# Prompt attention: ScalarE copies a half unit of the compression out of PSUM ahead of the turned probabilities

### Which function is being tuned?

```python
def compress(rows, pe, w1, w2, k_norm):
    ...
    seg = rows[:, :n_seg * CMP_STRIDE].reshape(B, n_seg, CMP_STRIDE, 2, A_KV, A_DH)
    w1r = w1.reshape(2, 2, CMP_STRIDE, A_DH, CMP_HID)
    per = jnp.einsum('bnjcgd,cxjdh->bnxcgh', seg, w1r)      # first layer: half units "x"
    hid = per[:, :-1, 0] + per[:, 1:, 1] + bias[:, None, :]
    ...

def nsa_combine(q, tq, o_cmp, idx, k_sel, v_sel, kw, vw, pw, g):
    ...
    p = masked_softmax(s, ...)                               # scores, exp, divide
    o_sel = jnp.einsum('tgam,tgmd->tgad', p, v_sel...)
    s = jnp.einsum('tgad,sgd->tgas', qg, kw) * scale
    p = masked_softmax(s, wmask[:, None, None, :])
    o_win = jnp.einsum('tgas,sgd->tgad', p, vw)
    ...
```

### What does the change do?

At even duos from 2 on, ScalarE's two copies of the half unit stand in front of the copy of duo d-1's turned probabilities, no longer behind it; likewise at the end of the loop. Nothing else is changed: the same instructions, on the same engines, with the same waits.

```diff
                 for g2 in range(2):
                     s_.activation(prob[:, d % 2, g2, 0:(qt + 1) * P], pS[:, d % 2, g2, 0:(qt + 1) * P], ACT.Exp, bias=nmx[:, d, g2:g2 + 1],
                                   accum_out=rs[:, d, g2:g2 + 1]).then_inc(p_ready, 1)
+                if d >= 2 and d % 2 == 0:
+                    hidden_split(nc, act, B, pH, 4 + d // 2 - 1)
                 if d >= 1:
                     copied(d - 1)
-                if d >= 2 and d % 2 == 0:
-                    hidden_split(nc, act, B, pH, 4 + d // 2 - 1)
+            hidden_split(nc, act, B, pH, 4 + ND // 2 - 1)
             copied(ND - 1)
-            hidden_split(nc, act, B, pH, 4 + ND // 2 - 1)
```

### What did one profiled run look like?

How to read it: one execution, slowest core, us unless ns; L and a number is a source line. 1 busy time by engine, 2 the same in 40 slices (tenths; PEclk the granted TensorE clock), 3 DMA queues, 4 the chain that set the end, 5 groups by cost and what they waited for, 6 DMA issues and landing times. The chain is left out here.

```text
span 2192.4 us, 37673 instructions
## 1 busy us (share of the span) xinstructions
PE 1996.6 (91%) x14849; PEld 1701.7 (78%) x14849; DVE 839.5 (38%) x1688; ACT 708.1 (32%) x1392; POOL 128.6 (6%) x244
## 2 busy tenths in 40 slices
PE   7999999999999699978999976999997699999998
PEld 7999999999999455566666644556554599989998
DVE  6233236423333344335344333554455322242332
ACT  6323222333333222213444441433333221232222
POOL 0000000000000101100000001122111011100000
PEclk9999999999999788878999997999998899999999
DMA  5552233333332424243343436788874822223320
GB/s 193 165 188 78 80 98 111 101 99 106 102 104 74 161 89 166 108 151 102 129 145 130 136 129 235 258 296 307 316 287 155 291 90 77 83 87 109 104 71 22
DMA packets 154354, 314.17 MB, mean 143 GB/s; under 512 B 18877, under 2 KB 68414, under 8 KB 151234
## 3 DMA queue, kind: packets, MB, share of 16 engines
q1 hardware_dynamic: 141208, 273.73, 37.2%
q0 software_dynamic: 11520, 37.76, 4.9%
q10 hardware_dynamic: 1450, 0.27, 0.1%
HBM read 279.70 MB, written 40.26 MB: 146 GB/s over the span
## 5 line engine op out<-in xcount | busy, mean ns | idle before, releaser
L257 PE MATMUL mm<-x_hi,w_hi 128*128 128x288 f32 x1696 | 368.8, 299 | 14.4 <-DVE w_lo L388 14.4
L257 PE MATMUL mm<-x_hi,w_lo 128*128 128x288 f32 x1696 | 364.6, 297 | 0.0
L257 PE MATMUL mm<-x_lo,w_hi 128*128 128x288 f32 x1696 | 364.2, 296 | 0.0
L257 PEld LDWEIGHTS mm<-x_hi,w_hi 128*128 128x128 f32 x1696 | 275.1, 190 | 16.0 <-issue 12.2
L388 DVE TENSOR_TENSOR w_lo<-w_raw,w_hi 128x1024 fp32r<-128x1024 f32 x106 | 129.8, 1225 | 386.6 <-ACT w_hi L287 386.6
L257 PEld LDWEIGHTS mm<-x_hi,w_lo 128*128 128x128 f32 x1696 | 274.4, 189 | 0.0
L257 PEld LDWEIGHTS mm<-x_lo,w_hi 128*128 128x128 f32 x1696 | 274.0, 189 | 0.0
L2039 PE MATMUL o_mm<-o_feat_hi,o_w_hi 128*128 128x288 f32 x1024 | 225.6, 302 | 24.9 <-DVE o_feat_lo L2114 17.6
L287 ACT ACTIVATE w_hi<-w_raw 128x1024 fp32r<-128x1024 f32 x106 | 112.2, 1060 | 344.4 <-PE mm L257 344.3
L2039 PE MATMUL o_mm<-o_feat_lo,o_w_hi 128*128 128x288 f32 x1024 | 221.6, 298 | 0.0
L2039 PE MATMUL o_mm<-o_feat_hi,o_w_lo 128*128 128x288 f32 x1024 | 221.2, 298 | 0.0
(11 more groups left out here) (416 smaller groups left out, 2441.6 us busy)
## 6 DMA issues: line engine op xcount, KB each, us to landing
wide<-pages SPq DMA_DIRECT2D x256, 256.0 KB, 4.4
w_raw<-w_in SPq DMA_DIRECT2D x106, 512.0 KB, 3.9
s_kv<-pages SPq DMA_DIRECT2D x128, 256.0 KB, 8.5
s_kv<-pages POOLq DMA_DIRECT2D x128, 256.0 KB, 6.6
o_w_raw<-w_out SPq DMA_DIRECT2D x16, 1024.0 KB, 7.9
o_w_raw<-ple_gate SPq DMA_DIRECT2D x16, 1024.0 KB, 6.7
m_state<-state SPq DMA_DIRECT2D x4, 2056.0 KB, 12.8
state_sample<-m_state SPq DMA_DIRECT2D x4, 2056.0 KB, 6.7
```

The source lines that it names most:

```text
L257: last = nc.tensor.matmul(mm[:, s % 3, y, 0:HALF], w[:, m % RING, kk, :], f[:, k, y * HALF:(y + 1) * HALF], start=k == 0 and i == 0, stop= ...
```

### How fast was the old version?

| | before |
|---|---|
| median of 3 runs | 2192.4 us |
| the profiled execution's own time | 2194.51 us |
| its span in the trace | 2192.4 us |
| PE (TensorE) busy | 1996.6 us, 91% |
| DVE (VectorE) busy | 839.5 us, 38% |
| ACT (ScalarE) busy | 708.1 us, 32% |
| POOL (GpSimd) busy | 128.6 us, 6% |
| duo loop of the prompt attention | about 1023 to 1303 us of the span |
| compression matmuls beside it (line 1111, `a_pH`) | 134.7 us busy, 27.3 us idle ahead of them |

### What was expected?

TensorE was taken to set the duo loop's pace. Saving 31 x (0.84 + 0.16) = 31 us at most, less 1 to 2 us, gave 2192.4 - 30 = 2162.4 us, range 2156 to 2174.

### Did it help?

Run time went down by 1.4%.

| | before | after |
|---|---|---|
| median of the runs (4 each) | 2192.78 us | 2159.48 us |
| lowest to highest | 2188.27 to 2194.59 us | 2159.34 to 2165.82 us |
| the profiled execution's own time | 2194.51 us | 2165.82 us |
| its span in the trace | 2192.4 us | 2163.8 us |

The ratio is 0.986, with a 95% interval of 0.9848 to 0.9872: the kernel is 1.4% faster, 33.3 us by the medians.

What follows compares the result with a forecast made beforehand.

Steps and rivals of the forecast that it cites:

- TensorE bounds the loop, and nearly all its idle time is that one wait: Duo loop: TensorE busy 63.44 of 70 us, ScalarE 34.08; 31 waits for ScalarE's second copy total 25.9 us.
- The two copies of the half unit fit into ScalarE's own wait: Even duos: both copies run from about 1159.3 to 1160.1, while ScalarE idles; turned probabilities are copied at the same moment.
- After four transposes the other copy slips by a few tenths of a us, and nobody waits for it: After half as many transposes, the probabilities' copy slips; TensorE needs it four compression matmuls, about 2 us, later.
- Each wait is worth more than its recorded idle time: 0.84 + 0.16 = 1.0 us, 31 us at most: At 31 even duos, saving includes 0.84 us recorded idle and about 0.16 us lost overlap: 31 us at most.
- 1 to 2 us taken off for duos where the copies end just after the scores: Duo loop: 1 to 2 us deducted from the saving for places where the copies end just after the scores.
- The later stages move forward unchanged: Behind the duo loop: all later stages stand behind a barrier and should move forward unchanged.
- The way to the slower side: Duo loop: probabilities' copy, 0.77 us later, delays transposes or scores at 31 places, old wait returns: 2216 us; slower chance 0.02.

### Why was the prediction right?

The main cause: the single PSUM buffer of the compression's half unit is free 0.8 us after the half unit is finished, where it was 1.7 us (after four transposes) or 2.7 us (after eight), because ScalarE now copies it out at once. Before, it waited first for the transposes and copied their result (1.03 us after eight, 0.60 us after four). TensorE, which sets the pace of the duo loop, had waited for it 31 times, 25.9 us together; after the change one such wait of 0.4 us is left, and the loop is 31.4 us shorter (279.2 to 247.8 us). The whole kernel went from 2192.78 to 2159.48 us; 2162.4 had been predicted, in a range of 2156 to 2174.

- **TensorE bounds the loop, and nearly all its idle time is that one wait.** Right: in stretches of 70 us of the loop it was busy 63.44 us before and 70.00 after, at a granted clock of 1.00 in both.
- **The two copies of the half unit fit into ScalarE's own wait.** Right: after eight transposes they run from 1142.71 to 1143.48, and the copy of the turned probabilities starts at 1143.58, just as the transposes end at 1143.55. With the new order at these 15 duos and at the loop's end alone the loop was 16.9 us shorter and the kernel took 2176.93 us (before, beside it: 2192.36).
- **After four transposes the other copy slips by a few tenths of a us, and nobody waits for it.** Right: it slips to about 0.4 us behind the transposes. With the new order at these 16 duos alone the loop was 14.8 us shorter (2176.61 us), and an extra ScalarE copy at all 31 duos, between the release of the buffer and the copy of the probabilities, which came 0.3 us later for it, left the loop at 247.7 us (2160.57 us).
- **Each wait is worth more than its recorded idle time: 0.84 + 0.16 = 1.0 us, 31 us at most.** Right in size, and slightly more than that most: 31.4 us over 31 duos is 1.01 us each; 16.9 / 15 = 1.13 where the recorded idle time was 0.94, and 14.8 / 16 = 0.93 where it was 0.70. What is recorded as idle starts only when the masking matmul ends, while without a wait the next matmul starts 0.12 us after that one's start. What the sum left out is that the row of eight compression matmuls behind a wait is 0.02 to 0.04 us longer (1.97 or 1.99 us against 1.95).
- **1 to 2 us taken off for duos where the copies end just after the scores.** This step missed: after four transposes the buffer is free at 1152.78 and TensorE comes to it at 1152.83, just in time, and all that was left is one wait of 0.4 us at the last even duo, where no scores are left to compute. So nearly nothing had to be taken off. The margin is thin, though: an extra copy ahead of the release brought 4.8 us of the loop back (2164.77 us), and every wait that came back was at a duo after four transposes.
- **The later stages move forward unchanged.** Right within the spread: 414.7 us from the loop's last copy to the output projection's load before, 412.7 to 418.6 us in the five other traces, and 475 us from there to the end. Executions of one kernel spread by up to 7 us, and the loop itself began anywhere from 1019.0 to 1023.3 us in the six traces, so the 1.9 us by which the medians moved more than the loop did aren't assigned to anything.
- **The way to the slower side, that TensorE comes to wait for the late probabilities or through late exponentials for its scores.** It did not occur: no wait of the scores for the exponentials is among the waits of the loop, and those of the values' matmuls for the copied probabilities are 3.6 us in the weight-load view, of which 1.4 us are the one at the loop's end that was there before. The other eight cost nothing: they are gaps of 0.29 us between the first weight loads for the values, and the kernel before has the same gap of 0.29 us at that place, without a wait that the profile shows (1110.54 us in its trace, against 1098.96 in the one after).

The Trainium skill, page "Perfetto Trace Analysis", section "Optimization Strategy", says that the same gap repeating on the engine that should be saturated can mean that there is not enough SBUF or PSUM for the next tile. By that rule, the trace agrees: 31 gaps of 0.84 us at one PSUM buffer. The same page of the Trainium skill, section "Matmuls", asks for independent groups of matmuls to rotate through different PSUM banks, so that copies out of one overlap the next group. Here an order on the copying engine let one bank do (0.4 us of wait left). It suffices because 0.9 to 1.8 us of other TensorE work, transposes and scores, lie between the end of one group and the start of the next, and the two copies take 0.8 us; at the last even duo, where only the transposes lie between them, the 0.4 us of wait are left.

### What carries over to other kernels?

Where the bottleneck engine waits for a single buffer, look at what the engine that frees it does between the moment at which the buffer is full and the moment at which it starts on it; if that is a wait for a later event (here 0.9 us for the transposes), put the release in front of that wait. Check both sides in the timeline: how long the delayed result may slip before anyone needs it, and how far ahead of need the buffer is now free (0.9 us at one kind of duo, 0.05 us at the other). For the value of such a wait take the distance from the last instruction before it to the first one after it, with and without the wait (1.22 or 0.99 us against 0.12), not the recorded idle time alone.

### What did the runs show of the hardware that was not expected?

ScalarE's copy of 64 x 256 f32 out of SBUF took 0.40 to 0.42 us, a little longer than the same size out of PSUM (0.36 to 0.38 us). And successive copies can overlap: after four transposes the one behind the extra copy started 0.32 to 0.33 us after it, although that one is shown as 0.42 us long; after eight transposes it started 0.43 us after it, without an overlap. Why the two cases differ is open. So after four transposes the extra copy of 0.42 us moved the release of the buffer by only about 0.31 us, and with the 0.05 us that TensorE had to spare about 0.25 us were lost at each of these duos, which is why it cost 4.8 us and not the 6 us that had been expected.
